# Ranks dealt over the gather's slots in steps of five, and two spare weight buffers for expert 30

### What does this kernel compute?

```python
def hmoe(x, p):
    t = x.reshape(bsz * L, D_MODEL)                     # 576 rows in all, 1024 wide, fp32
    ...                                                 # top-1 group of 4, then top-2 experts of its 8
    expert_id = g_idx[:, None] * EXPERTS_PER_GROUP + top_i
    combine = jnp.einsum("tk,tke->te", gates, jax.nn.one_hot(expert_id, N_EXPERTS, dtype=f32))
    out = jnp.zeros_like(t)
    for e in range(N_EXPERTS):                          # w_gate[e], w_up[e]: 1024 x 256; w_down[e]: 256 x 1024
        hid = jax.nn.silu(t @ p["w_gate"][e]) * (t @ p["w_up"][e])
        out = out + (hid @ p["w_down"][e]) * combine[:, e:e + 1]
    return out
...
y = rmsnorm(h, p["norm_final"])
```

### Which lines change?

`iota_int`'s first 80 columns, from which `slot_id` is copied, were 0 to 79 in order; now column 5 j + t holds 16 t + j. So rank r lies in slot 5 (r mod 16) + r div 16, and the empty slots lie among the filled ones. Expert 30's gate and up weights of the first pass get buffers of their own: two of the three row buffers and the two gain rows. SyncE loads them as soon as the second gather has landed, ahead of every reload. Expert 30's down weights stay in their set. `norm_final`, whose place is one of the gain rows, is loaded once expert 30 has its gate and up products, where it was loaded right behind the last reload.

```diff
+DEAL = 5 if CAP % 5 == 0 else 4
...
+        spare_loaded = [sem("spare_gate_loaded"), sem("spare_up_loaded")]
...
+        SPARE = NE - 2
+        WSPARE = [rows[:, 1:3, :].rearrange("p a n -> p (a n)"), gain[:, :, :].rearrange("p a n -> p (a n)")]
...
         def wait_expert_chunk(eng, part, n, i, p):
             s = set_of(n)
-            eng.wait_ge(WSEM[s][part], 16 * LOADS[s] * p + 16 * i + 16 * (WDENSE[s, part] + load_no(n) + 1))
+            if n == SPARE and part < 2 and isinstance(p, int):
+                eng.wait_ge(spare_loaded[part], 16)
+                return
+            less = 1 if s == set_of(SPARE) and part < 2 and not isinstance(p, int) else 0
+            eng.wait_ge(WSEM[s][part], 16 * LOADS[s] * p + 16 * i + 16 * (WDENSE[s, part] + load_no(n) + 1 - less))
...
+            def load_spare():
+                sp.wait_ge(f_stored[1], 32)
+                sp.wait_ge(f_stored[2], 16)
+                wait_filled(sp, "fT", NT - 1, 1)
+                sp.wait_ge(normed, NORM_F + NT)
+                sp.wait_ge(gathered[1], 16)
+                for part in range(2):
+                    sp.dma_start(WSPARE[part], experts_of[part][SPARE]).then_inc(spare_loaded[part], 16)
+
             def reload(p, i, n, used_by):
                 N = NE * p + BODY * i + used_by
-                for part in range(3):
+                for part in range(2 if n == SPARE and isinstance(p, int) else 0, 3):
...
                     for s, part in PREFETCH:
                         wait_filled(sp, *WFREE[s, part])
                         load_part(s, s, part)
+                    load_spare()
...
             sp_pass(0)
-            sp.wait_ge(normed, NORM_H + NT)
+            sp.wait_ge(gu_done, SPARE + 1)
             load_gain(0, "norm_final")
...
-            step(pool.iota(iot[:, 0:CAP], [[1, CAP]], base=0, channel_multiplier=0))
+            for turn_ in range(DEAL):
+                step(pool.iota(iot[:, turn_:CAP:DEAL], [[1, CAP // DEAL]], base=turn_ * (CAP // DEAL),
+                               channel_multiplier=0))
...
             def gate_up(N, n, i, p, reused=True):
                 s, b = set_of(n), n % 2
-                gate, up = [w.rearrange("p (k n) -> p k n", k=KD) for w in WSET[s][0:2]]
+                spare = n == SPARE and isinstance(p, int)
+                gate, up = [w.rearrange("p (k n) -> p k n", k=KD) for w in (WSPARE if spare else WSET[s][0:2])]
```

### What did one profiled run look like?

How to read it: one execution, slowest core, us unless ns; L and a number is a source line. 1 busy time by engine, 2 the same in 40 slices (tenths; PEclk the granted TensorE clock), 3 DMA queues, 4 the chain that set the end, 5 groups by cost and what they waited for, 6 DMA issues and landing times. The chain is left out here.

```text
span 893.9 us, 21582 instructions
## 1 busy us (share of the span) xinstructions
PE 826.7 (92%) x9261; PEld 678.5 (76%) x9261; DVE 339.3 (38%) x761; ACT 220.0 (25%) x497; POOL 145.3 (16%) x173
## 2 busy tenths in 40 slices
PE   5999999999999999999999997799999999888935
PEld 4778777877878888778888885677888887677722
DVE  2897986435630132402223447311121121111116
ACT  4402225434221100212211212122222222221203
POOL 1294100014400000000000000122223323222100
PEclk9999999999999999999999988699999999999978
DMA  9741272122123900511111426599999999999335
GB/s 254 222 123 33 40 206 93 49 69 72 63 95 134 361 11 1 189 50 46 48 48 71 165 71 245 205 357 363 384 386 380 380 395 365 371 363 331 122 109 232
DMA packets 76534, 167.60 MB, mean 188 GB/s; under 512 B 25712, under 2 KB 56560, under 8 KB 63616
## 3 DMA queue, kind: packets, MB, share of 16 engines
q1 hardware_dynamic: 61060, 151.45, 47.7%
q0 software_dynamic: 6144, 9.45, 3.2%
q10 hardware_dynamic: 9276, 5.93, 2.1%
HBM read 158.09 MB, written 17.88 MB: 197 GB/s over the span
## 5 line engine op out<-in xcount | busy, mean ns | idle before, releaser
L941 PE MATMUL bank<-act_a,weight_ring 128*128 128x288 f32 x768 | 191.3, 410 | 1.2 <-ACT act_a L1486 1.2
L941 PEld LDWEIGHTS bank<-act_a,weight_ring 128*128 128x128 f32 x768 | 146.5, 192 | 41.7 <-ACT act_a L1486 1.7
L1229 PE MATMUL bank<-weight_ring,act_b 128*128 128x256 f32 x512 | 114.2, 385 | 0.0
L1229 PEld LDWEIGHTS bank<-weight_ring,act_b 128*128 128x128 f32 x512 | 98.4, 193 | 13.6
L1838 DVE TENSOR_TENSOR region_t<-region_t,bank 128x160 f32<-128x160 f32 (+3 forms) x47 | 15.5, 331 | 138.5 <-PE bank L1406 138.0
L1406 PE MATMUL bank<-region_t,weight_ring 128*64 128x80 f32 x1536 | 57.3, 234 | 6.6 <-DMA weight_ring<-in_w_up 4.7
L1406 PEld LDWEIGHTS bank<-region_t,weight_ring 128*64 128x64 f32 x1536 | 54.6, 139 | 10.6 <-DMA weight_ring<-in_w_up 5.5
L867 POOL DMA_INDIRECT expert_rows<-region_r,scatter_now x32 | 30.1, 941 | 190.9 <-DVE region_r L2344 190.9
L1130 PE MATMUL bank<-weight_ring,region_u 128*128 128x256 f32 x256 | 56.6, 380 | 0.0
L1130 PEld LDWEIGHTS bank<-weight_ring,region_u 128*128 128x128 f32 x256 | 48.4, 190 | 6.5
L1486 ACT ACTIVATE act_a<-bank 128x512 f32<-128x512 f32 (+1 forms) x46 | 22.7, 524 | 124.3 <-PE bank L908 97.2
(11 more groups left out here) (351 smaller groups left out, 1149.1 us busy)
## 6 DMA issues: line engine op xcount, KB each, us to landing
weight_ring<-in_w_up SPq DMA_DIRECT2D x17, 1024.0 KB, 18.5
weight_ring<-in_w_down SPq DMA_DIRECT2D x10, 1024.0 KB, 18.5
weight_ring<-in_w_in SPq DMA_DIRECT2D x8, 1024.0 KB, 8.6
region_g<-in_w_up SPq DMA_DIRECT2D x8, 1024.0 KB
region_g<-in_w_gate SPq DMA_DIRECT2D x8, 1024.0 KB, 21.6
conv_io<-in_w_gate SPq DMA_DIRECT2D x8, 1024.0 KB, 20.8
conv_io<-in_w_down SPq DMA_DIRECT2D x8, 1024.0 KB, 23.7
weight_ring<-in_w_gate SPq DMA_DIRECT2D x7, 1024.0 KB, 20.2
```

The lines of the kernel that those rows point to most:

```text
L941: m = pe.matmul(ps[:, 0:HALF], slot(c)[:, k, P * (mt % 2):P * (mt % 2 + 1)], x[:, k, HALF * h:HALF * (h + 1)], start=(k == 0), stop=(k == ...
L1229: m = pe.matmul(ps[0:L, CW * cc:CW * (cc + 1)], x[:, k, t0:t0 + L], slot(c)[:, k, :], start=(k == 0), stop=(k == KD - 1))
```

### How fast was the old version?

| | before |
|---|---|
| median of 3 runs | 891.29 us (889.91 to 895.24) |
| the profiled execution: its time / its span | 895.63 us / 893.9 us |
| TensorE busy | 826.7 us (92%) |
| VectorE / ScalarE / GpSimd busy | 339.3 / 220.0 / 145.3 us |
| queue of the weight loads (q1) | 151.45 MB, 47.7% of 16 engines' span |
| queue of gathers and scatters (q0) | 9.45 MB, 3.2% |

### What happened to the run time?

Run time went down by 1.2%.

The changed kernel takes 881.88 us (median of 4 runs, 880.04 to 883.0) against 891.84 us before (4 runs, 889.91 to 895.24): 10.0 us less, a ratio of 0.9882 with a 95% interval of 0.9847 to 0.9917. The profiled executions lie further apart, 893.9 us of span before and 879.8 after, since the one before (895.63 us) is the slowest of its four runs; so times come from the medians, and the two traces only tell where the difference lies.

The account below looks back on a forecast made before the run. The prediction took TensorE's own work to bound the expert stage, with only 10.3 us of late waits for up weights to win. From 891.3 us it took off 1 and 8, giving 882.3 us, range 877.5 to 889.0.

Parts of the forecast that it names:

- That late waits for weights are what can be won: Expert stage from 740 us on: TensorE's waits for up weights, 10.3 us together, are the most the change can win.
- That five neighbouring slots share an engine: Gathers and scatters: if 16 engines serve neighbouring slots, the filled 36 of 80 lie on 45% of the engines.
- The size of the dealing, 8 us: Late expert stage: with rows spread evenly, the loaded engines finish several microseconds earlier, which wins 8 us.
- Most of the waits: Expert stage: the share of TensorE's late waits for weights, 10.3 us together, that even spreading removes, taken as 8 us.
- The size of the spare buffers, 1 us: DMA gap from 570.5 to 579 us takes two 1 MB parts; only expert 30's late load shortens, 1 us.
- The sum: Whole kernel: 891.3 us less 1 for the spare buffers and 8 for the dealing gives 882.3 us.
- The feared loss: End of launch: the final gain's 512 KB land after the last scatter and delay the combination; about 895 us with unchanged waits.

### Why was the prediction right?

The kernel got faster by 10.0 us, from 891.84 to 881.88 us, because the rows of the gathers and scatters now fall evenly on the 16 DMA engines. With the ranks dealt and nothing else changed, the last of the 16 shares of a weight load landed 3.7 us after the first at 780 to 820 us instead of 25.8, TensorE's waits for weights fell from 10.9 us to none, and the kernel took 882.21 us against 891.85. 882.3 us was predicted, by this mechanism, on the condition that neighbouring slots share an engine. Point by point:

- **That late waits for weights are what can be won.** The prediction took the waits for the up weights in the second half of the stage, 10.3 us, as the most that the change can win. After the change no wait for a weight is left, and the medians fell by 10.0 us, and by 10.9 us when the kernel was run again on another occasion. As a strict limit the step was slightly too tight: all waits for weights together were 10.9 us, and in the two profiled executions TensorE's idle time in the stage fell by 11.9 us, from 14.9 to 3.0. TensorE's own work, which was to stay, is counted 2.75 us shorter there; why is not shown.
- **That five neighbouring slots share an engine.** This was read from a DMA share of 0.45 at the end of the stage, 7 of 16 engines, beside 36 filled of 80 slots, also 45%. It held, though the single loads show six engines clearly late, by 14 to 27 us, and not seven. Of the 16 shares of a 1 MB weight load the last landed 25.8 us after the first at 780 to 820 us; with the ranks dealt and nothing else changed, 3.7 us; and with the blocks of five moved whole to other places, so that filled slots lie all over the partitions but each block except one is full or empty, 25.7 us again, and no gain (895.93 us against 891.85). The Trainium skill, page "DMA: Bandwidth & Descriptors", section "Why a DMA increments its semaphore by 16 and not by 1", says that a transfer goes to the largest number of engines up to 16 that divides the outermost dimension of both its sides. An estimate from that is 16 engines with five slots each for 80 slots. The runs with whole and with dealt blocks of five agree with it, 25.7 us against 3.7.
- **The size of the dealing, 8 us.** It was somewhat too small: alone it measured 9.6 us (882.21 against 891.85 us). "Most of the waits" was taken to go, and all of them did.
- **The size of the spare buffers, 1 us.** Alone they measured 0.8 us (891.05 against 891.85), with an interval of the ratio that holds 1 (0.9966 to 1.0008). The reason given stands: the gap of some 8 us ahead of the first reload, in which the DMA engines were idle, could take the 2 MB, but experts 5 to 29 are still loaded in the old order, each when the expert before it in its buffers is done, and it was their loads that came late: the 16 shares drifted 25.7 us apart all the same.
- **The sum.** A gain of 9 us was forecast and 10.0 measured: the dealing was taken 1.6 us too small and the spare buffers 0.2 us too large, and the two parts measured alone, 9.6 and 0.8 us, are uncertain by 3.7 and 1.9 us (half of their 95% intervals). That the time came within 0.4 us of the forecast is in part luck, as the sum started from 891.3 us and the kernel before measured 891.84.
- **The feared loss**, that the 512 KB of the final gain would come too late, did not come: issued at 830.55 us they landed 3.8 us later, long before the last scatter landed at 848.65 us. With the spare buffers alone, where loads still came late, they were issued at 837.58 us and landed 3.7 us later, the last scatter at 855.49.

### What carries over to other kernels?

A mean DMA share near 1.0 can hide slow engines: here it was 0.97 to 1.01 from 620 to 820 us while six of 16 engines fell behind by up to 27 us, and a load is there only when its last share is. Look for a share that falls below 1.0 while consumers still wait, and for issues that begin to take microseconds. Where an indirect transfer has empty slots, put the filled ones evenly into the groups that share an engine, rather than all at the front: here one change of an index constant removed every wait for weights. The spare buffers, which held weights of one expert out of 32, brought 0.8 us that the noise hides: more buffers help the loads that they hold, and here the late ones were others.

### What did the runs show of the hardware that was not expected?

A weight load's issue on SyncE's queue, 0.33 us as a rule, mostly took 1.2 to 5.7 us once the slowest shares lagged by 20 us or more, from 723.78 us on in the kernel before. With the spare buffers alone the lag came later, and so did the long issues, from 755.81 us on with a lag again of about 20 us. In the changed kernel the issues stayed at 0.3 to 0.4 us from 630 us on. The lag stopped growing at about 26 us. By these runs late engines delay not only what they carry but also the start of the next loads; that the one causes the other is read from their coming together and was not tested by itself.

Which engines carry the full blocks of five neighbouring slots seems to matter too. With spare buffers in both, the seven blocks that an average expert fills at places 0 to 6 (ranks in order) took 891.05 us (ratio 0.9987, interval 0.9966 to 1.0008), and the same blocks at places 0, 7, 14, 5, 12, 3 and 10 took 895.93 us (1.0043, 1.002 to 1.0066), 4.9 us more; the rate from 620 to 740 us was 369 to 381 GB/s there against 370 to 387. The reason stays open. The Trainium skill, page "DMA: Bandwidth & Descriptors", section "Latency and other measured facts", says that engines 7 and 15 are usually slower than the others in traces; no run here shows single engines by number.
